# The last expert pair's results added by a slot-by-token product, the other pairs' result rows loaded during its products

## The edit

The zeroing of `expert_rows` is new: eight DMAs write zeros into it during the first mixer, so that rows of the last pair read as zero. Pairs 0 to 30 scatter as before; the last pair no longer scatters. Once the 31 scatters have landed, the four loads of result rows are issued behind the last weights, into ring buffers 2 and 3, which are free by then. ScalarE weighs the rows after the last pair's Silu, VectorE mixes them after its copy of `hT`.

For the last pair a matrix `place` of 128 slots by 512 tokens is built in advance: TensorE spreads the gates over all partitions after pairs 1 and 2, and VectorE makes `place` from the slots' token numbers in pair 16. In `combine` TensorE transposes the mixed rows, and multiplies the last pair's result rows, still in `sb_tiles`, by `place` in 16 products of 128x256; VectorE adds both to `h`. The squares are taken in chunks of 128x256 instead of 128x1024, the preparation of `square` moves behind the additions of the rows on VectorE, and the load of the fourth tile of the second block's weights waits for the last of the 16 products. Pairs that spill are added by such products too; this part is cut from the diff.

```diff
+                for n in range(2 * NT):
+                    sp.dma_start(Y_rows[n * P:(n + 1) * P], A["zeros"]).then_inc(rows_cleared, 16)
...
+                sp.wait_ge(most_stored, 1)
+                sp.wait_ge(used[UP], PAIRS - 1)
+                placed = Y_rows.rearrange("(j i p) d -> i p j d", j=2, p=P)
+                for i in range(NT):
+                    sp.dma_start(expert_sums(wr, i), placed[i]).then_inc(got[i], 16)
...
-                sp.wait_ge(all_stored, 1)
-                placed = Y_rows.rearrange("(j i p) d -> i p j d", j=2, p=P)
-                for i in range(NT):
-                    sp.dma_start(expert_sums(wr, i), placed[i]).then_inc(got[i], 16)
...
-                for q in range(PAIRS):
+                pool.wait_ge(rows_cleared, 16 * 2 * NT)
+                for q in range(PAIRS - 1):
...
+                for u in range(2):
+                    pool.wait_ge(stored[u], 16 * ((PAIRS - u) // 2))
+                pool.sem_inc(most_stored, 1)
...
+                def gates_broadcast(j):
+                    pe.wait_ge(diagonal, j + 1)
+                    if j:
+                        pe.wait_ge(gate_out, j)
+                    for i in range(NT):
+                        last = nc.tensor.matmul(ps[:, 5, i * P:(i + 1) * P], core.ones[:], place[:, i * P:(i + 1) * P], start=True, stop=True)
+                    last.then_inc(gate_ps, 1)
...
+                    if q in (1, 2):
+                        gates_broadcast(q - 1)
+                pe.sem_inc(spill_ps, 1)
...
+                def gate_diagonals(j):
+                    for i in range(NT):
+                        last = dve.tensor_scalar(place[:, i * P:(i + 1) * P], ident[:], gates[:, j, i:i + 1], None, ALU.mult)
+                    last.then_inc(diagonal, 1)
...
+                def seat_tokens(assigned, out, step):
+                    step(dve.tensor_scalar(seat[:, 0:1], assigned, P - 1, None, ALU.bitwise_and))
+                    step(dve.tensor_scalar(seat[:, 1:2], assigned, 7, None, ALU.logical_shift_right))
+                    step(dve.tensor_copy(seatf[:], seat[:]))
+                    step(dve.tensor_tensor(low[:], count[:], seatf[:, 0:1].to_broadcast([P, P]), ALU.is_equal))
+                    step(dve.tensor_tensor(high[:], count[:, 0:2 * NT], seatf[:, 1:2].to_broadcast([P, 2 * NT]), ALU.is_equal))
+                    for i in range(NT):
+                        c = slice(i * P, (i + 1) * P)
+                        step(dve.scalar_tensor_tensor(out=out[:, c], in0=gate_of[:, 0, c], scalar=high[:, i:i + 1], in1=low[:],
+                                                      op0=ALU.mult, op1=ALU.mult))
+                        step(dve.scalar_tensor_tensor(out=part[:], in0=gate_of[:, 1, c], scalar=high[:, NT + i:NT + i + 1], in1=low[:],
+                                                      op0=ALU.mult, op1=ALU.mult))
+                        step(dve.tensor_tensor(out[:, c], out[:, c], part[:], ALU.add))
+                SEAT_STEPS = 5 + 3 * NT
+
+                def mix(i):
+                    g = expert_sums(wr, i)
+                    dve.wait_ge(got[i], 16)
+                    dve.wait_ge(weighed, i + 1)
+                    dve.scalar_tensor_tensor(out=g[:, 0], in0=g[:, 0], scalar=gates[:, 0, i:i + 1], in1=g[:, 1],
+                                             op0=ALU.mult, op1=ALU.add).then_inc(mixed, 1)
...
+                    if q == 1:
+                        gate_diagonals(0)
+                    elif q == 2:
+                        gates_out(0)
+                        gate_diagonals(1)
+                    elif q == 3:
+                        gates_out(1)
+                    elif q == PAIRS // 2:
+                        dve.wait_ge(count_in, 16)
+                        dve.wait_ge(gate_out, 2)
+                        seat_tokens(block_tok[:, PAIRS - 1, 1:2], place, step)
+                for i in range(NT):
+                    mix(i)
+                dve.sem_inc(spill_added, 2)
...
+                def weigh(i):
+                    g = expert_sums(wr, i)
+                    act.wait_ge(got[i], 16)
+                    act.activation(g[:, 1], g[:, 1], ACT.Copy, scale=gates[:, 1, i:i + 1]).then_inc(weighed, 1)
+
                 for q in range(PAIRS):
                     activate(act, q)
+                    if q == PAIRS - 1:
+                        for i in range(NT):
+                            weigh(i)
                     result_out(act, q % 2, q, 16 * (q // 2))
...
+        last_rows = core.w.tiles[:, 3].rearrange("p k c -> p (k c)")
+        sq, spare = wr[7].rearrange("p (k c) -> p k c", c=SEQ), wr[6]
...
+        LAST_BANKS, SUM_BANKS, PLAIN_BANKS = (4, 5, 6), (7, 0), (1, 2)
+        EARLY_LAST = 3
...
+            w = second_weights(A)
+            for u in range(U):
+                if u == U - 1:
+                    sp.wait_ge(last_ps, 2 * KD)
+                sp.wait_ge(core.w.summed[u], turns)
+                sp.dma_start(core.w.tiles[:, u], w[u]).then_inc(core.w.ready[u], 16)
+                if u == 1:
+                    rows_ahead(core, sp, A["w_v2"])
...
+            def turn_rows(i):
+                if i >= 2:
+                    pe.wait_ge(t_added, i - 1)
+                for k in range(KD):
+                    last = nc.tensor.transpose(ps[:, 2 * (i % 2) + k // 4, (k % 4) * P:(k % 4 + 1) * P],
+                                               g[i][:, 0, k * P:(k + 1) * P], ident[:])
+                last.then_inc(t_ps, 1)
+
+            def last_pair(n, chunks):
+                for k in chunks:
+                    m = KD * n + k
+                    if m >= 3:
+                        pe.wait_ge(last_added, m - 2)
+                    nc.tensor.matmul(ps[:, LAST_BANKS[m % 3], 0:HALF_TOKENS], last_rows[:, k * P:(k + 1) * P], place[:, half(n)],
+                                     start=True, stop=True).then_inc(last_ps, 1)
+
             def total(n):
+                if n == 0:
+                    pe.wait_ge(gains_ready, 1)
+                else:
+                    pe.wait_ge(t_added, NT)
                 for k in range(KD):
-                    last = nc.tensor.matmul(ps[:, 2 * n + 1, 0:HALF_TOKENS], square[:, k], sq[:, k, half(n)],
+                    pe.wait_ge(squared, KD * n + k + 1)
+                    last = nc.tensor.matmul(ps[:, SUM_BANKS[n], 0:HALF_TOKENS], square[:, k], sq[:, k, half(n)],
                                             start=k == 0, stop=k == KD - 1)
                 last.then_inc(summed, 1)
 
-            for i in range(NT):
-                pe.wait_ge(mixed, i + 1)
-                for k in range(KD):
-                    last = nc.tensor.transpose(ps[:, 2 * i + k // 4, (k % 4) * P:(k % 4 + 1) * P],
-                                               g[i][:, 0, k * P:(k + 1) * P], ident[:])
-                last.then_inc(t_ps, 1)
-            pe.wait_ge(gains_ready, 1)
-            pe.wait_ge(squared, 2)
+            turn_rows(0)
+            turn_rows(1)
+            last_pair(0, range(KD))
+            turn_rows(2)
+            turn_rows(3)
+            last_pair(1, range(EARLY_LAST))
             total(0)
-            pe.wait_ge(squared, 4)
+            last_pair(1, range(EARLY_LAST, KD))
             total(1)
             for n in range(2):
                 pe.wait_ge(folded, n + 1)
-                nc.tensor.matmul(ps[:, 2 * n, 0:HALF_TOKENS], core.ones[:], plain_sq[:, n, 0], start=True, stop=True).then_inc(plain, 1)
+                nc.tensor.matmul(ps[:, PLAIN_BANKS[n], 0:HALF_TOKENS], core.ones[:], plain_sq[:, n, 0], start=True, stop=True).then_inc(plain, 1)
 
         def scalar_first(act):
-            def weigh(i):
-                act.wait_ge(got[i], 16)
-                act.activation(g[i][:, 1], g[i][:, 1], ACT.Copy, scale=gates[:, 1, i:i + 1]).then_inc(weighed, 1)
-
-            for i in range(NT):
-                weigh(i)
-            for i in range(NT):
-                act.wait_ge(added, i + 1)
-                act.activation(sq[:, :, i * P:(i + 1) * P], tile(h, i), ACT.Square).then_inc(squared, 1)
-            for n in range(2):
+            def squares(n):
+                for k in range(KD):
+                    act.wait_ge(last_added, KD * n + k + 1)
+                    act.activation(sq[:, k, half(n)], h[:, k, tokens(n)], ACT.Square).then_inc(squared, 1)
+
+            def root(n):
                 act.wait_ge(inv4, n + 1)
                 act.activation(r4[:, half(n)], m4[:, half(n)], ACT.Sqrt).then_inc(root4, 1)
+
+            act.activation(r4[:, 0:1], core.ones[:, 0:1], ACT.Sqrt)
+            squares(0)
+            root(0)
+            squares(1)
+            root(1)
 
...
-                pool.wait_ge(squared, 2 * n + 2)
+                pool.wait_ge(squared, KD * (n + 1))
...
+            def add_rows(i):
                 dve.wait_ge(t_ps, i + 1)
-                dve.tensor_tensor(tile(h, i), tile(h, i), ps[:, 2 * i:2 * i + 2].rearrange("p b (k c) -> p (b k) c", c=P),
```

(143 more changed lines are left out.)

23 lines of the change are left out of this document (8 added, 15 removed).

## What the kernel has to compute

```python
def hier_moe(u, wg, bg, we, be, w_gate, w_up, w_down):
    ...
    gates = g_p * e_p / jnp.sum(e_p, axis=-1, keepdims=True)
    ...
    xs = t_pad[slot_tok].reshape(n_blocks, MOE_BLOCK, D)
    def expert_block(args):
        xb, e = args
        hdn = jax.nn.silu(xb @ w_gate[e]) * (xb @ w_up[e])
        return hdn @ w_down[e]
    ys = lax.map(expert_block, (xs, block_expert)).reshape(n_slots, D)
    out = jnp.zeros((n_tok + 1, D), f32).at[slot_tok].add(ys.astype(f32) * slot_gate[:, None])[:n_tok]
    ...
def first_block(...):
    h = h + hier_moe(rmsnorm(h, ffn_norm[l]), ...)
    return rmsnorm(h, final_norm)[:, N_META:]
def second_block(...):
    h = rmsnorm_2(x, norm_mix_g[l])
    proj = h @ w_in[l]
    ...
```

## Where the time went without the edit

| | |
|---|---|
| time, median of 3 runs | 3035.93 us (3031.72 to 3040.26) |
| profiled execution, its own time | 3034.49 us |
| its span | 3032.6 us |
| TensorE busy | 2375.4 us (78%) |
| VectorE busy | 1379.8 us (45%) |
| ScalarE busy | 544.2 us (18%) |
| GpSimd busy | 721.4 us (24%) |
| DMA | 1051.89 MB, mean 347 GB/s |

### One profiled run, no edit

The page is one execution under the profiler, slowest core; times in us unless marked ns, Lnnn a source line. Parts: engine busy times, 40 slices in busy tenths (PEclk is TensorE's granted clock), DMA queues, the critical chain, the costliest instruction groups (busy, mean ns, idle before and its releaser), DMA issues. The chain is left out here.

```text
span 3032.6 us, 28747 instructions
## 1 busy us (share of the span) xinstructions
PE 2375.4 (78%) x10620; PEld 1202.3 (40%) x10620; DVE 1379.8 (45%) x3209; ACT 544.2 (18%) x1381; POOL 721.4 (24%) x628
## 2 busy tenths in 40 slices
PE   8999898878887878699998898777666766555555
PEld 5754343323332333256877554444323232111111
DVE  4251300000000000066434767677876777777775
ACT  3131100000000000032121312222222222222221
POOL 0000000000000000013401333334444444444443
PEclk9999999999999999999999999999888888777777
DMA  4104899999999999731335999999999999999998
GB/s 151 35 14 199 336 425 427 426 426 426 427 426 426 426 426 426 300 139 56 105 134 189 415 426 425 426 426 425 407 426 426 426 426 425 419 421 417 425 420 347
DMA packets 141403, 1051.89 MB, mean 347 GB/s; under 512 B 22272, under 2 KB 25424, under 8 KB 50768
## 3 DMA queue, kind: packets, MB, share of 16 engines
q0 software_dynamic: 82944, 545.32, 43.1%
q1 hardware_dynamic: 58320, 504.73, 40.4%
HBM read 1054.16 MB, written 20.97 MB: 355 GB/s over the span
## 5 line engine op out<-in xcount | busy, mean ns | idle before, releaser
L2361 PE MATMUL psum<-peer_ring,peer_block 128*64 128x512 f32 x2040 | 618.9, 742 | 407.7 <-DVE peer_block L2691 407.5
L2208 POOL DMA_INDIRECT peer_ring<-in_peer_uv,peer_pick x512 | 583.2, 1139 | 889.3 <-PE psum L2361 677.5
L2643 DVE CUSTOM_DVE_ANT_0 peer_ring<-peer_ring,sb_rows 128x1024 f32<-128x1024 f32 x512 | 626.1, 1224 | 348.3 <-DMA peer_ring<-in_peer_uv,peer_pick 340.7
L1199 PE MATMUL psum<-ffn1w_w,sb_y 128*64 128x512 f32 x1632 | 388.3, 631 | 97.8 <-DMA ffn1w_w<-in_w_up 65.0
L2361 PEld LDWEIGHTS psum<-peer_ring,peer_block 128*64 128x64 f32 x2040 | 149.9, 162 | 786.6 <-DVE peer_block L2691 565.5
L1244 DVE TENSOR_TENSOR sb_y<-psum,sb_y 128x512 f32<-128x512 f32 x32 | 22.1, 691 | 854.3 <-ACT sb_y L1227 854.3
L1199 PEld LDWEIGHTS psum<-ffn1w_w,sb_y 128*64 128x64 f32 x1632 | 141.2, 145 | 343.1 <-issue 341.5
L1299 POOL DMA_INDIRECT expert_rows<-sb_tiles,ffn_block_tok x32 | 32.2, 1006 | 870.7 <-ACT sb_tiles L1233 844.0
L2488 ACT ACTIVATE peer_acts<-peer_dots 128x2 f32<-128x2 f32 x255 | 51.9, 203 | 1028.5 <-DVE peer_dots L2643 1028.3
L1220 PE MATMUL psum<-ffn1w_w,moe_hT 128*64 128x512 f32 x832 | 184.3, 594 | 29.0 <-DVE moe_hT L1249 29.0
L1633 PE MATMUL psum<-sb_y,sb_tiles 128*128 128x256 f32 (+1 forms) x608 | 158.8, 419 | 0.2 <-ACT mix_Q L1863 0.2
(11 more groups left out here) (471 smaller groups left out, 2712.6 us busy)
## 6 DMA issues: line engine op xcount, KB each, us to landing
ffn1w_w<-in_w_gate SPq DMA_DIRECT2D x52, 2048.0 KB, 38.5
ffn1w_w<-in_w_down SPq DMA_DIRECT2D x52, 2048.0 KB, 38.9
ffn1w_w<-in_w_up SPq DMA_DIRECT2D x50, 2048.0 KB, 37.4
sb_tiles<-in_w_in2b SPq DMA_DIRECT2D x56, 512.0 KB, 6.2
sb_tiles<-in_w_query SPq DMA_DIRECT2D x30, 512.0 KB, 8.2
sb_rows<-in_w_up SPq DMA_DIRECT2D x7, 2048.0 KB, 36.1
moe_w_late<-in_w_up SPq DMA_DIRECT2D x7, 2048.0 KB, 40.9
sb_tiles<-in_w_out SPq DMA_DIRECT2D x24, 512.0 KB, 3.5
```

The source lines that it names most:

```text
L1199: last = nc.tensor.matmul(ps[r, bank], xT[:, u, k, r], weights(slots[half], k, F, 0, F), start=k == 0, stop=k == KD - 1)
L2208: pool.indirect_dma_start(out=ring[:, slot], out_offset=None, in_=A["peer_uv"], in_offset=bass.IndirectOffsetOnAxis(ap=pick[:, i, j:j + 1] ...
L2361: last = nc.tensor.matmul(ps[PART * a:PART * a + PART, BANK[i] + c], block_of[:, b % BLOCKS, a], ring[:, slot, D + 512 * c:D + 512 * (c + 1)],
L2643: dve.tensor_tensor_reduce(ring[:, n % RING, 0:D], ring[:, n % RING, 0:D], hr[:, FAN * (i % 2) + x], 1.0, 0.0, ALU.mult, ALU.add, dots[:, ...
```

## Measured

Change in run time: +0.29%.

The changed kernel takes 3043.86 us, the median of six runs (3042.76 to 3046.91), against 3033.39 us for the kernel before in the same comparison; the ratio of the two is put at 1.0029 with a 95% interval of 1.0019 to 1.0039. The change made the kernel about 9 us slower by this ratio (10.5 us by the two medians). The profiled execution took 3043.45 us; its span is 3041.6 us, 9.0 us more than before.

What follows compares the result with a forecast made beforehand. The prediction took a serial chain of 34.2 us, from the last down product to the second block's first product, as the bound; 9 us gained less 7.5 given back left 1.5 gained, forecasting 3034 us, range 3027 to 3041.

Steps and rivals of the forecast that it cites:

- 7.5 us given back: From the first transpose to the second block's first product: the chain grows from 20.5 us to an estimated 28.
- 9 us gained: Between the last down product and the transposes: most of 13.7 us goes, so the transposes begin at about 1280.
- 28 us were forecast: Transposes to the second block's first product, with added additions, products, `square` preparation and GpSimd's tree: 28 in place of 20.5.
- the stage between the last down product and the second block's first product: Serial chain from 1275.7 us to 1309.9 said to bound the kernel where the change acts; 34.2 us at stake.
- the rows load and are weighed under the down product: Before the last down product's end: 4 MB of rows load in 1260 to 1270 us, DMAs 18% busy; weighing fits.
- the end of the block costs 3 us beside the copy: Before the transposes: 3 us of 13.7 allowed for block end, loops over spilled pairs and the copy of about 1.22.
- the preparation of `square` adds 2 us: Behind the transposes on VectorE: eight small operations, until now hidden under loads, at a quarter us each, estimated 2 us.
- GpSimd's tree for the second half stands ahead of the first product: Behind the second half's squares: tree of 2.34 us and two smaller steps, about 4.4 us, before the first input product.
- 16 more additions cost VectorE some 7 us and 16 more products TensorE 8: Behind the transposes: additions of 128x256 some 7 us more; products at about 0.52 us each 8 us, partly overlapped.
- The way to a slower kernel that was named: Early row loads take bandwidth from last pair's up and down weights, delaying products up to 9 us; slower: chance 0.07.
- the 3043 us given for this way: Kernel time if early row loads delay the last pair's products and the chain behind grows as estimated: about 3043 us.

## Afterwards

### Why the prediction was wrong

The kernel became slower, by a ratio of 1.0029, because the change lengthened the chain behind the transposes by 11.9 us (20.55 to 32.45) and shortened the part in front of them by only 2.2 us (13.70 to 11.53). The forecast was 7.5 us given back and 9 us gained. The main cause of the loss is two things in that chain. With the preparation of the matrix `square` moved to the start of `combine`, where VectorE waits, the chain is 6.7 us shorter (25.72); with GpSimd's tree for the second half left out as well, another 3.1 us (22.59). That kernel takes 0.9984 of the time before (0.9974 to 0.9994), although its first product comes only 0.5 us earlier than before; what else makes it shorter lies behind this stage and is not shown. The remaining 2.0 us over the 20.55 before may be the added products and additions; this was not tested.

Against the forecast, 6.8 us are missing in front of the transposes, by two steps that failed, and 4.5 behind them (28 us were forecast), by a third.

- That the stage between the last down product and the second block's first product is what counts: right. It grew by 9.7 us and the span by 9.0. The zeroing and the building of `place` cost nothing that shows: the down product ended at 1275.64 us, 1275.66 before.
- That the rows load and are weighed under the down product, since the DMAs were 18% busy from 1260 to 1270 us: this step failed. The average share of a stretch said that there was room, but not when the loads may start. They wait for the scatter of the last pair but one, which takes 10 us to land among the last weights (2.5 us was enough for the last pair's scatter before, when the weights were through), and stand behind those weights in the queue. They were issued at 1259.89, and the last mix ended 5.5 us after the product, where the forecast had it before the product's end and only the copy of the last results, 1.2 us, behind it: 4.3 us. The four weighings also stand ahead of that copy in ScalarE's order, so it came at 1279.67 and not at 1275.7, but it was done before the last mix.
- That the end of the block costs 3 us beside the copy: this step failed too. From the last mix to the transposes pass 6.0 us, 3 more than allowed, of which 5.3 are the loop over spilled pairs, which runs no pair here; with the loop behind one condition 0.75 us are left, and the time falls to a ratio of 1.0003. The same edit in the kernel before gains 1.5 us in the trace and nothing that the times can show (0.9996, 0.9987 to 1.0006): there most of the loop was hidden behind a scatter and loads, and the change uncovered it. So the trace of the kernel before, from which the 3 us were allowed, could not show the loop's price. The Trainium skill, Advanced Engine Details and Errata, section Control Flow Timing, gives about 51 ns for a branch and 108 ns for a compare with branch; eight turns of two compares and a branch would by it be an estimated 2 us, and the measured 5.3 us decide.
- That the preparation of `square` adds 2 us: the term was mis-sized, at 2 us for what cost 6.7. The operations alone take 2.06 us, as forecast, where they are done early. In the changed kernel they take 3.4 us on the chain (1298.1 to 1301.5) beside two additions of GpSimd's first tree, and TensorE stands idle for 3.65 us meanwhile; its granted clock in the next 6.6 us is 0.55, so near the lower of its two levels, and the first half's sum takes 6.65 us in place of 3.62. Neither the company of GpSimd nor the clock had a price in the forecast. Done at the start of `combine`, where VectorE waits for TensorE, the preparation costs nothing, and the ratio is 1.0008. In two other kernels the sum took 5.12 and 5.41 us after the same pause, so 1.2 to 1.5 of the 6.7 us vary between profiles.
- That GpSimd's tree for the second half stands ahead of the first product: right, its last product ended at 1319.24 us and the first product started at 1319.62. What was missed is that the tree now runs beside the first half's normalization, which took 6.81 us in place of 3.28 and ended at 1319.51. Without the tree it takes 3.25, and the ratio is 1.0009. As the tree alone would have held the first product almost as long, the collision is shown, but not that it cost more than an estimated 0.8 us of the tree's 3.1. The Trainium skill, SBUF — State Buffer, section Who interferes with whom, says that a VectorE instruction with two SBUF inputs contends with a GpSimd instruction that reads SBUF, and that such contention is an exclusive lock. The trace agrees, with one operation of 0.48 us stretched to 2.57 beside an addition of 2.63.
- That 16 more additions cost VectorE some 7 us and 16 more products TensorE 8, partly beside each other: about right. The additions took 6.5 us (the first eight 3.36, 0.42 each), the products 7.9. With the preparation moved, the chain takes 25.72 us where the forecast without its 2 us for the preparation has 26: the rest of that sum came out, although it did not know of the collision.
- The way to a slower kernel that was named, row loads that delay the last pair's weights and products, did not happen: the down product ended as before. That the time came out near the 3043 us given for this way is luck.

Each of the three edits alone (the preparation moved, the second tree left out, the loop behind one condition) brings the ratio to between 1.0003 and 1.0009. How the first two add up with the loop edit was not tried.

### What to carry to other kernels

When a change removes a wait, look for everything that ran beside that wait: here a preparation and GpSimd's second tree had been free and a loop nearly so, and the removal put the loop in full on the path while the new order put the other two in the way. A low average DMA share says that bytes fit, not that the load may start; its start is the landing of what it waits for. Before moving VectorE work, check what GpSimd does in the same microseconds, and keep small preparations in places where VectorE waits anyway.

### What the runs showed of the hardware

- A loop of eight turns whose condition is never true holds the end of a block back by 5.3 us (6.02 us from the last operation to the next block with it, 0.75 us without).
- A VectorE operation with two inputs in SBUF and a GpSimd addition do not run at once: eight operations of 0.48 us took 6.81 us beside three additions, of which three operations took 2.57, 1.48 and 0.94, each to 0.3 us behind the end of an addition. GpSimd lost little: 2.63, 1.32 and 0.79 us, against 2.34, 1.27 and 0.73 in the kernel before.
- A pause of 3.65 us on TensorE was followed by a sum at a granted clock of 0.55: 6.65 us for 8 products that take 3.62 at the higher level. In the run with the preparation moved there was no pause, the clock was 1.00 (the line below) and the sum took 3.62. The price of the same pause varied: in two other kernels the sum took 5.12 us (clock 0.72) and 5.41 us (0.69).
- The scatter of 128 rows landed in 10 us while the queues were full of weights (DMA share 0.93 from 1249.8 to 1259.8 us), and in 2.5 us when they were through (0.16 from 1277.5 to 1280.1 in the kernel before).

```profile
1296.90:1300.40 3.50, 3.50 (x18) 3.09 (x17) 1.46 (x4) 0.00 (x0) 2.47 (x3) 1.00 0.00 0
```
